# Moving the score product and its addition within the slots of a gated DeltaNet scan

## What was changed

On TensorE the score product comes behind the first products of the two oldest live groups, and before those of the others. On VectorE its addition comes behind the scores, the first merge and the key copy of the group that is at k = 1 or 2, and before the new state. Operations, shapes, buffers and waits are the same.

```diff
--- before.py
+++ after.py
@@ -695,9 +695,11 @@
             for sl in plan:
                 if sl["y"]:
                     pe_y(pe, *sl["y"])
+                for N, h, g, k in sl["live"][0:2]:
+                    pe_first(pe, N, h, g, k)
                 if sl["o"]:
                     pe_o(pe, *sl["o"])
-                for N, h, g, k in sl["live"]:
+                for N, h, g, k in sl["live"][2:]:
                     pe_first(pe, N, h, g, k)
                 pe_between(pe, sl["h"], sl["rel"], 0)
                 if sl["y"]:
@@ -1647,14 +1649,14 @@
                 if 0 <= i - 3 < NPB and is_conv(i - 3):
                     dve_tok(dve, 0, i - 3)
             for sl in plan:
-                if sl["o"]:
-                    dve_o(dve, *sl["o"])
                 for N, h, g, k in sl["live"]:
                     if k == 1:
                         dve_scores(dve, N, g)
                     if k == 2:
                         dve_merge(dve, N, g, 1)
                         dve_keys(dve, N)
+                if sl["o"]:
+                    dve_o(dve, *sl["o"])
                 if sl["y"] and sl["y"][1] < NST - 1:
                     dve_state(dve, *sl["y"], Sb, Sb_ok)
                     dve_state(dve, *sl["y"], Sf, Sf_ok)
```

## What the kernel has to compute

```python
def gated_delta_rule(q, k, v, g, beta):          # per direction, chunks of the sequence
    ...
    A = jnp.where(strict, jnp.einsum('nbhid,nbhjd->nbhij', kb, kc) * decay, 0.0)
    rhs = jnp.concatenate([vc * bc[..., None], kb * jnp.exp(G)[..., None]], axis=-1)
    sol = lax.linalg.triangular_solve(A + jnp.eye(CHUNK, dtype=A.dtype), rhs,
                                      left_side=True, lower=True, unit_diagonal=True)
    u, w = sol[..., :dv], sol[..., dv:]
    qk = jnp.einsum('nbhid,nbhjd->nbhij', qc, kc) * decay
    ...
    def step(S, xs):
        u_c, w_c, q_c, qk_c, k_c, gl = xs
        v_new = u_c - jnp.einsum('bhck,bhkv->bhcv', w_c, S)
        o = jnp.einsum('bhck,bhkv->bhcv', q_c, S) + jnp.einsum('bhij,bhjv->bhiv', qk_c, v_new)
        S = gl * S + jnp.einsum('bhck,bhcv->bhkv', k_c, v_new)
        return S, o
```

## The kernel as it stood

| what | before |
|---|---|
| time, median of 3 (lowest to highest), us | 2109.34 (2108.76 to 2187.03) |
| profiled execution: time / span of its slowest core, us | 2100.19 / 2098.6 |
| spans of the eight cores, us | 2076.3 to 2098.6 |
| TensorE matmul busy / share | 1712.9 us / 82% |
| VectorE busy / share | 1012.3 us / 48% |
| ScalarE busy / share | 877.3 us / 42% |
| GpSimd busy / share | 560.2 us / 27% |
| chain that ended last | PE 62%, DVE 11%, issue 9%, DMA 7%, ACT 6% |
| first and last score product, us of the span | 284.0 and 1181.2 |

### Profiler output for the unedited kernel

One profiled execution on the slowest core, in us unless ns is written; L12 is line 12 of the kernel. 1 busy time (PEld: TensorE's weight loads), 2 busy tenths in 40 slices (PEclk: granted clock), 3 DMA queues, 4 the chain that ended last, 5 costly groups with the idle time before them and its releaser, 6 DMA issues.

```text
span 2098.6 us, 44141 instructions; the slowest of 8 cores (2076.3 to 2098.6 us)
## 1 busy us (share of the span) xinstructions
PE 1712.9 (82%) x14043; PEld 1070.6 (51%) x14174; DVE 1012.3 (48%) x2653; ACT 877.3 (42%) x2265; POOL 560.2 (27%) x766
## 2 busy tenths in 40 slices
PE   6449888887888888888888397597449899999998
PEld 2435456555555556555566286486314444444443
DVE  0532455666566555665556346746644423223212
ACT  2834345555455544554434514615523324233211
POOL 0012233132322422232112256566501102112010
PEclk9559999979999889988999599799769999999999
DMA  8631001000010000002232221100099969879490
GB/s 269 239 43 11 6 2 15 4 7 2 7 12 2 7 2 2 7 15 69 96 100 70 28 38 22 21 2 1 16 235 172 200 136 119 131 117 127 83 141 40
DMA packets 156684, 137.21 MB, mean 65 GB/s; under 512 B 22320, under 2 KB 139824, under 8 KB 156464
## 3 DMA queue, kind: packets, MB, share of 16 engines
q0 software_dynamic: 118816, 55.68, 22.1%
q1 hardware_dynamic: 37648, 78.70, 11.4%
HBM read 181.65 MB, written 8.39 MB: 91 GB/s over the span
## 4 chain that ended last, share of the span: by engine, by line
PE 62%; DVE 11%; issue 9%; DMA 7%; ACT 6%; POOL 2%; SPq 1%; DVEq 1%; ACTq 0%; POOLq 0%
PE bank L78 60%; DMA wst<-w_fi 3%; DMA xt<-xs 2%; PE bank L81 2%; DVE yT L109 2%; ACT Xs L87 2%; DVE Sf L103 2%; SPq L115 1%; ACT L84 1%; DVE Sb L103 1%; POOL ksq L93 1%; ACT yT L87 1%; DVE rts L93 1%; DMA aT<-w_out 1%; DVE rst L106 1%
## 5 line engine op out<-in xcount | busy, mean ns | idle before, releaser
L109 DVE CAST_PREDICATED yT<-lm,bank 128x256 bf16<-128x256 uint8 (+1 forms) x728 | 270.8, 407 | 287.7 <-PE bank L78 208.1
L78 PE MATMUL bank<-yT,wst 128*128 128x512 bf16 x1380 | 311.7, 384 | 13.4 <-DMA wst<-w_fi 9.6
L87 ACT CAST Xs<-bank 128x256 bf16<-128x256 f32 x624 | 210.9, 379 | 112.3 <-PE bank L78 110.5
L78 PEld LDWEIGHTS bank<-yT,wst 128*128 128x128 bf16 x1408 | 138.2, 99 | 180.4 <-issue 21.7
L115 POOL DMA_DIRECT2D wst<-w_fi x88 | 78.0, 893 | 442.1 <-PE bank L78 436.1
L87 ACT CAST yT<-bank 128x256 bf16<-128x256 f32 (+2 forms) x188 | 87.3, 464 | 230.4 <-PE bank L78 228.8
L78 PE MATMUL bank<-hT,wqk 128*128 128x512 bf16 (+2 forms) x719 | 178.8, 378 | 3.0 <-ACT Lrow L87 1.5
L93 POOL TENSOR_TENSOR Ks<-ktg,neG 128x256 bf16<-128x256 bf16 x104 | 63.7, 612 | 414.7 <-DVE ktg L90 403.1
L93 DVE TENSOR_TENSOR aT<-bank,sg 128x512 bf16<-128x512 f32 x88 | 60.8, 691 | 225.2 <-PE bank L78 184.1
L78 PE MATMUL bank<-yT,Mn 128*128 128x128 bf16 x1248 | 152.6, 230 | 19.1 <-DVE yT L109 6.8
L78 PE MATMUL bank<-wfo,aT 128*128 128x512 bf16 x690 | 151.9, 379 | 0.7
(11 more groups left out here) (243 smaller groups left out, 3392.6 us busy)
## 6 DMA issues: line engine op xcount, KB each, us to landing
wst<-w_fi POOLq DMA_DIRECT2D x88, 512.0 KB, 9.3
xt<-xs SPq DMA_DIRECT2D x34, 512.0 KB, 5.6
ob<-w_fo SPq DMA_DIRECT2D x22, 512.0 KB, 8.1
kT<-ada_w SPq DMA_DIRECT2D x8, 1024.0 KB, 5.2
vtok<-ada_w SPq DMA_DIRECT2D x8, 1024.0 KB, 5.3
x<-xo SPq DMA_DIRECT2D x16, 512.0 KB, 9.7
out<-ob SPq DMA_DIRECT2D x16, 512.0 KB, 2.9
adw<-ada_w SPq DMA_DIRECT2D x2, 2048.0 KB, 13.7
```

The lines of the kernel that those rows point to most:

```text
L78: return self.real.matmul(out, lhsT, rhs, start=start, stop=stop) if self.real else Nothing()
L87: return self.real.copy(out, in_) if self.real else Nothing()
L109: return self.real.copy_predicated(out, mask, data) if self.real else Nothing()
```

## On the chip

Run time went up by 3.0%.

| what | before | after |
|---|---|---|
| time, median, us | 2109.34 | 2172.74 |
| ratio, with its 95% interval | 1 | 1.030 (1.0285 to 1.0315) |
| span of the slowest core in the profile, us | 2098.6 | 2167.5 |
| from the first to the last addition to `oacc`, mean of the eight cores, us | 899.9 | 960.7 |
| median granted TensorE clock, the two dies | 0.905, 0.906 | 0.895, 0.896 |

The kernel became slower by 3.0%, some 63 us, and 60.8 us of it lie between the first and the last addition, inside the scan. Some executions of both kernels fell into a slower state with a lower clock on one die or both; the ratio and all comparisons here use the others. The first fence is the timeline of core 1 of the changed kernel, in a slot of the kind of the earlier trace rows, with a convolution; columns as there.

What follows compares the result with a forecast made beforehand. The prediction took the scan as bound by a lockstep ring of TensorE, ScalarE and VectorE in which delays last; late slots summed to 41 us, less a little for the clock, plus 37: 2146 us, from 2119 to 2162.

Steps and rivals of the forecast that it cites:

- The main cause: Second step of each pair, 64 slots: state product waits for the later addition in its bank; 0.67 us late with a convolution.
- 15 late ones: Late slots with a convolution, where a step follows a scored one: 0.65 us each, 10 us in all.
- 24 early ones: Early slots where a step follows a scored one: other waits hide part, 0.33 us each, 8 us in all.
- 9 without a convolution: Slots whose state product had started long before the key copy ended: 0.84 us late each, 8 us in all.
- 16 of the last head: Slots of the last head where a step follows a scored one: 0.95 us each, 15 us in all.
- the sum of 41 us: Estimated delay over the four classes of second-step slots in the scan: 10, 8, 8 and 15 us.
- the first merge win 0.15 to 0.3 us: On VectorE, where the addition had held the matrix's first merge, 0.15 to 0.3 us come back.
- moving the score product was taken as free: On TensorE the score product already ran in a wait for VectorE's new state, so little is removed; no size given.
- the gain taken off for the clock: A little comes back in the granted clock, taking the 41 us sum to plus 37.
- The other way out: State product seldom holds the slot; freed first products and merges save 0.1 us in 128 slots, about 2097 us; no separate chance.

## Looking back

### Why the prediction was right in direction and too small

The prediction gave 2146 us (2119 to 2162), 37 us more than before; 2172.74 were measured, 63 more and 11 above the range. The likeliest outcome, within 2% of before (0.59), didn't come; slower by over 2% (0.39) did.

**The main cause stood in it, and is shown.** VectorE's addition of the score product to the rows comes behind the first merge and the key copy. In the 64 slots in which a step follows a scored one, TensorE's product for the state has to wait for that addition, since both use one bank. With the addition alone moved, and the score product left where it was, the kernel took a ratio of 1.0215 (1.0199 to 1.023), about 45 us. With the addition put back by one place, ahead of the key copy, the changed kernel gained 13 us (2159.56 against 2172.74), as the 0.21 us by which the state product started sooner says for 64 slots. The Trainium skill, page "PSUM — Partial Sum Buffer", section "PSUM bank collisions raise a hardware error", says why such a wait can't be dropped although the columns differ: a write by TensorE and a read by VectorE in one bank and partition quadrant collide whatever their columns. All kernels here keep the wait, so no run shows the collision; the trace shows the price of keeping it, 43.7 us of TensorE waiting for the addition in one core where it had been 5.8.

**The slots' sizes were right, but for one class.** The prediction added up a delay for each of the 64 slots, by class; "early" are the first eight such slots of each of the first three heads, and three of the 24 have no convolution. What was measured is the growth of the distance from the key copy in such a slot to the next key copy, mean of the eight cores.

| slots | forecast, us each | whole change | addition alone |
|---|---|---|---|
| 15 late ones, with a convolution (two without) | 0.65 | 0.90 | 0.70 |
| 24 early ones | 0.33 | 0.77 | 0.61 |
| 9 without a convolution | 0.84 | 1.11 | 0.90 |
| 16 of the last head (12 could be measured) | 0.95 | 1.27 | 0.98 |

For the addition the sum of 41 us was close to its 45, in part by luck: the slots of the last column add up to 49 us, and the scan of that kernel grew by 43, so other slots gave some back. Only the early slots were put far too low: I took it that other waits (for the gate's scaling, for the copies of the head before) would hide part of the delay. They hid less of it. The prediction also let the first merge win 0.15 to 0.3 us, without a term in the sum; no run separates that.

**The step that failed: moving the score product was taken as free.** It had run in a wait ahead of the first products, so the prediction gave its new place no term at all. But a place that is free is lost when one leaves it: behind the first products TensorE has work ready, and the product now stands in the way of it. Moved alone it cost a ratio of 1.0093 (1.0059 to 1.0126), 17 us. With it moved only in the 64 slots with a step the scan grew by 10.5 us; there it delayed the products that the first merge takes, and the merge, by 0.12 us in the one slot that was read (with the product moved everywhere), which would make 64 x 0.12 = 7.7 us. With it moved only in the other 64 the scan grew by 7.0 us; by what path isn't shown. Its later addition played little part: with the product alone moved, TensorE's waits for the addition were 6.7 us in one core instead of 5.8. Of the missing 26 us this term is 17; the addition is 4 (45 against 41), and the gain taken off for the clock another 4.

**The clock did not give anything back.** The forecast took off 4 us for it. The median granted clock of the dies went down from 0.905 and 0.906 to 0.895 and 0.896. The fall lies in the scan: from the first to the last addition the mean of the eight cores went from 0.914 to 0.890, behind it from 0.924 to 0.921. What it cost wasn't separated from the waits, so a part of the time put down to the two moves may be the clock's.

**The other way out did not occur.** The prediction's rival was that the state product is seldom what a slot waits for, and that 0.1 us would be saved in each of 128 slots, for about 2097 us. The measured 2172.74, and TensorE's waits for the addition, 53 times in one core instead of 15, rule it out.

### What to carry to other kernels

An operation that runs in a wait can cost nothing there; give its new place a price of its own, even when it is only 0.05 us of work, and multiply it by the slots. Before moving a reader of a bank behind other work of its engine, list who writes that bank next. The writer pays for everything now ahead of the reader: here the state product started 0.97 us behind the first merge instead of 0.32. In a scan of short slots, where each slot waits for the last, such delays add slot by slot, and two halves of a change can be priced one by one: 0.93% and 2.15% made 3.0%.

### What the runs showed of the hardware that was not expected

A matmul of 128 columns placed between the products of two groups delayed the next products by 0.12 us (in one slot, counted from the first products, 0.81 instead of 0.69), twice the spacing of about 0.06 us at which matmuls of this shape follow each other in a row elsewhere in the trace of before (starts at 445.91, 445.97 and 446.02 us in the same slot). The traces don't tell where the rest goes.

Single places took far more than their class, in the mean of the eight cores: the distance between the 15th and 16th key copy of a head grew by 1.4 to 2.1 us in the first three heads, and that between the second and third of the second and third head by 2.9 and 1.9 us. Why is open.
